# Two transformer blocks in one launch: tokens in four pieces, squares added in pairs, and a new order of the opening

## The diff under test

The tokens come in four transfers of two chunks each, behind the first constants instead of ahead of them. The squares are added in four pairs, each pair is summed over the channels by its own accumulating product, and the additions no longer depend on one another. The spreading of the condition stands behind the first turn_mod, writes banks 2 and 3, and its copies on ScalarE come after the first mod_rows copy; the first projection waits for them. The second condition product (early_mod(1)) stands behind the first projection step, and block 2, the projection's, is loaded second. Elsewhere some pairs of semaphores (y_squares and y_centred, qk_normed and oa_normed) become one each, with the same events counted.

```diff
+TOKEN_PIECES = 4
+OPENING_ORDER = (0, 2, 1, 3, 4)
...
-COND_TURNED = 1
+COND_TURNED = 2
...
+        def mod_turned(n):
+            return S("mod_turned"), n + 1 if n < COND_TURNED - 1 else n + 2
+
-        PREPARED = {"squares_added": 0, "early_mod": KD - 1, "early_coefs": KD}
+        PREPARED = {"squares_added": 0, "early_mod": KD // 2, "early_coefs": KD // 2 + 1}
...
             sp.dma_start(cond, dram["cond"]).then_inc(S("cond_in"), 16)
-            sp.dma_start(tokens, dram["tokens"]).then_inc(S("tokens_in"), 16)
             first = CONST["headones"][0]
             sp.dma_start(consts[:, 0:first], dram["consts"][:, 0:first]).then_inc(S("tables_in"), 16)
+            for n in range(TOKEN_PIECES):
+                part = slice(n * KD // TOKEN_PIECES, (n + 1) * KD // TOKEN_PIECES)
+                sp.dma_start(tokens[:, part, :], dram["tokens"][:, part, :]).then_inc(S("tokens_in%d" % n), 16)
...
-            for b in range(W_OUT):
+            for b in OPENING_ORDER + tuple(range(W_IN, W_OUT)):
...
             pe.wait_ge(S("tables_in"), 16)
-            pe.wait_ge(S("cond_act"), 1)
-            for kc in range(KD):
-                last = mm(bank(kc // 4)[:, kc % 4 * P:(kc % 4 + 1) * P], cond_act[:, kc, 0:1].to_broadcast([P, P]), ident,
-                          start=True, stop=True)
-            last.then_inc(S("mod_turned"), 1)
-            pe.wait_ge(*prepared("squares_added", KD - 1))
-            mm(bank(7), cst("ones"), squares[:, 0, :], start=True, stop=True).then_inc(S("norm_sums"), 1)
+            for n in range(KD // 2):
+                pe.wait_ge(*prepared("squares_added", n + 1))
+                last = mm(bank(7), cst("ones"), squares[:, 2 * n, :], start=n == 0, stop=n == KD // 2 - 1)
+            last.then_inc(S("norm_sums"), 1)
             pe.wait_ge(S("cond_act"), 1)
             early_mod(0)
             turn_mod(0)
-            early_mod(1)
+            for kc in range(KD):
+                last = mm(bank(2 + kc // 4)[:, kc % 4 * P:(kc % 4 + 1) * P], cond_act[:, kc, 0:1].to_broadcast([P, P]),
+                          ident, start=True, stop=True)
+            last.then_inc(S("mod_turned"), 1)
+            pe.wait_ge(S("cond_act"), 3)
             have_block(pe, FIRST_IN)
             first_projection(0)
+            early_mod(1)
+            first_projection(1)
             turn_mod(1)
-            first_projection(1)
             early_mod(2)
...
-                if name == "norm1":
-                    act.wait_ge(S("mod_turned"), COND_TURNED)
-                    for b0 in range(2):
-                        A(cond_rows[:, b0 * 512:(b0 + 1) * 512], bank(b0), ACT.Copy).then_inc(S("cond_act"), 1)
...
-            act.wait_ge(S("tokens_in"), 16)
-            norm("norm1", tokens, squares, KD, TB, 7, root, EPS)
+            norm("norm1", tokens, squares, KD, TB, 7, root, EPS,
+                 wait=lambda c: act.wait_ge(S("tokens_in%d" % (c * TOKEN_PIECES // KD)), 16))
             for n in range(N_ADA):
                 act.wait_ge(S("mod_rows"), n + 1)
...
                 A(mod_rows[:, n % 2, :], bank(4 + n % 2), ACT.Copy).then_inc(S("mod_rows_kept"), 1)
+                if n == 0:
+                    act.wait_ge(S("mod_turned"), COND_TURNED)
+                    for b in range(2):
+                        A(cond_rows[:, b * 512:(b + 1) * 512], bank(2 + b), ACT.Copy).then_inc(S("cond_act"), 1)
...
-            for c in range(1, KD):
+            for c in range(1, KD, 2):
                 dve.wait_ge(S("norm_squares"), c + 1)
-                if c >= 2:
-                    dve.wait_ge(*prepared("squares_added", c - 1))
-                tt(squares[:, 0, :], squares[:, 0, :], squares[:, c, :], ALU.add).then_inc(S("prepared"), 1)
+                tt(squares[:, c - 1, :], squares[:, c - 1, :], squares[:, c, :], ALU.add).then_inc(S("prepared"), 1)
```

More of the change, by code:

```diff
@@ L1193, in _ @@
             for j in range(NJ):
-                pe.wait_ge(S("y_squares"), j + 1)
+                pe.wait_ge(S("y_terms"), j + 1)
                 for half in range(2):
@@ L1316, in rotate_heads @@
                 if 0 <= e < 10:
-                    pe.wait_ge(S("qk_normed"), e + 1)
+                    pe.wait_ge(S("heads_normed"), HEAD_NORMS["qk"] + e + 1)
                     if e >= 2:
@@ L1434, in _ @@
             dense_product("branch_a", lambda kc: oa[:, kc, :], L,
-                          wait_rhs=lambda kc: pe.wait_ge(S("oa_normed"), kc + 1),
+                          wait_rhs=lambda kc: pe.wait_ge(S("heads_normed"), HEAD_NORMS["oa"] + kc + 1),
                           wait_bank=lambda e, j: e.wait_ge(S("branch_a_steps"), 2 * (j + 1)))
@@ L1606, in _ @@
                 if n >= 2:
-                    act.wait_ge(S("mod_turned"), COND_TURNED + n - 1)
+                    act.wait_ge(*mod_turned(n - 2))
                 A(mod_rows[:, n % 2, :], bank(4 + n % 2), ACT.Copy).then_inc(S("mod_rows_kept"), 1)
+                if n == 0:
+                    act.wait_ge(S("mod_turned"), COND_TURNED)
+                    for b in range(2):
+                        A(cond_rows[:, b * 512:(b + 1) * 512], bank(2 + b), ACT.Copy).then_inc(S("cond_act"), 1)
                 for c in (2 * n, 2 * n + 1):
@@ L1830, in _ @@
                 act.wait_ge(*mix_sums("centred", j // 2 * 2 + 2))
-                A(ysq[:, j, :], four_chunks(2)[:, j, :], ACT.Square).then_inc(S("y_squares"), 1)
+                A(ysq[:, j, :], four_chunks(2)[:, j, :], ACT.Square).then_inc(S("y_terms"), 1)
             act.wait_ge(*mix_sums("var", 1))
@@ L1835, in _ @@
             for j in range(NJ):
-                A(y[:, 0, j, :], four_chunks(2)[:, j, :], ACT.Copy, scale=prm("gn_g", j)).then_inc(S("y_centred"), 1)
+                A(y[:, 0, j, :], four_chunks(2)[:, j, :], ACT.Copy, scale=prm("gn_g", j)).then_inc(S("y_terms"), 1)
             norm("norm2", xres, sq2, KD, TX, 7, root, EPS, wait=lambda c: act.wait_ge(S("residual_added"), c + 1))
@@ L2070, in _ @@
                 two = slice(2 * n, 2 * n + 2)
-                dve.wait_ge(S("mod_turned"), COND_TURNED + n + 1)
+                dve.wait_ge(*mod_turned(n))
                 tt(early[:, :, two, :], turned_mod[:, :, two, :], early_b[:, :, two, :], ALU.add)\
@@ L2311, in scale_head @@
                 dve.wait_ge(*mix_sums("factor", j // 2 * 2 + 2))
-                dve.wait_ge(S("y_centred"), j + 1)
+                dve.wait_ge(S("y_terms"), NJ + j + 1)
                 tt(y[:, 0, j, :], four_chunks(6)[:, j, :], y[:, 0, j, :], ALU.mult).then_inc(S("y_scaled"), 1)
@@ L2433, in normed_head @@
                 if e >= 1:
-                    dve.wait_ge(S(name + "_normed"), e)
+                    dve.wait_ge(S("heads_normed"), HEAD_NORMS[name] + e)
                 V_.reciprocal(rs2, rt2).then_inc(S("head_recips"), 1)
@@ L2437, in normed_head @@
                 stt(out=head, in0=head, scalar=gain, in1=rs2, op0=ALU.mult, op1=ALU.mult)\
-                    .then_inc(S(name + "_normed"), 1)
+                    .then_inc(S("heads_normed"), 1)
             for i in range(13):
```

## The computation

```python
def rms_norm(x, g):
    xf = x.astype(jnp.float32)
    y = xf * lax.rsqrt(jnp.mean(xf * xf, axis=-1, keepdims=True) + NORM_EPS)
    return (y * g.astype(jnp.float32)).astype(x.dtype)

def modulate(h, shift, scale):
    return h * (1 + scale) + shift

def first_block(x, c, ctx, c_ctx, ada_w, ada_b, norm1_g, ...):
        mod_x = jax.nn.silu(c) @ ada_w[l] + ada_b[l]
        mod_c = jax.nn.silu(c_ctx) @ ada_w[l] + ada_b[l]
        sh1, sc1, g1, sh2, sc2, g2 = [m[:, None, :] for m in jnp.split(mod_x, 6, axis=-1)]
        sh1c, sc1c, g1c, sh2c, sc2c, g2c = jnp.split(mod_c, 6, axis=-1)
        h = modulate(rms_norm(x, norm1_g[l]), sh1, sc1)
        hc = modulate(rms_norm(ctx, norm1_g[l]), sh1c, sc1c)
        y, yc = token_mixer(h, hc, w_in[l], ...)
        x = x + g1 * y
        h = modulate(rms_norm(x, norm2_g[l]), sh2, sc2)
        x = x + g2 * conv_ffn(h, ffn_w_up[l], ...)
```

## Baseline

| what | before |
|---|---|
| time, median of 3 runs | 1231.81 us (1230.05 to 1234.22) |
| the profiled execution: time, and span of its trace | 1234.84 us, 1233.0 us |
| mean granted TensorE clock | 0.986 |
| busy share PE, DVE, ACT | 94%, 46%, 28% |
| DMA rate in the first three of 40 slices of the page (30.8 us each) | 393, 396, 257 GB/s |
| bytes issued first: cond, params, tokens, first consts, first weight block | 8, 307.5, 2048, 129, 2048 KB |

### Profiler output for the unedited kernel

One profiled execution on the slowest core, in us unless ns is written; L12 is line 12 of the kernel. 1 busy time (PEld: TensorE's weight loads), 2 busy tenths in 40 slices (PEclk: granted clock), 3 DMA queues, 4 the chain that ended last, 5 costly groups with the idle time before them and its releaser, 6 DMA issues.

```text
span 1233.0 us, 23399 instructions
## 1 busy us (share of the span) xinstructions
PE 1158.6 (94%) x10163; PEld 805.4 (65%) x10163; DVE 564.9 (46%) x1134; ACT 340.4 (28%) x782; POOL 128.9 (10%) x177
## 2 busy tenths in 40 slices
PE   5999988788799999999999999999999979999997
PEld 2434877677688888888888887667687743333322
DVE  4389535456556999993142722563162130000101
ACT  4335345455323221111011211444521032111102
POOL 0001644444101001220000000000000010000000
PEclk9999899999899999999999999999999979999999
DMA  9962000000337433344343333111245459999993
GB/s 393 396 257 119 2 20 15 19 12 17 144 146 293 177 137 137 137 144 166 137 167 137 137 137 137 69 69 69 91 195 201 199 191 406 424 421 421 421 422 141
DMA packets 27398, 225.57 MB, mean 183 GB/s; under 512 B 3424, under 2 KB 5600, under 8 KB 6688
## 3 DMA queue, kind: packets, MB, share of 16 engines
q1 hardware_dynamic: 26752, 222.17, 45.8%
q0 software_dynamic: 400, 1.58, 0.4%
q10 hardware_dynamic: 144, 0.31, 0.1%
HBM read 220.91 MB, written 1.05 MB: 180 GB/s over the span
## 4 chain that ended last, share of the span: by engine, by line
PE 86%; DVE 7%; ACT 3%; issue 3%; DMA 1%; SPq 0%; DVEq 0%; ACTq 0%
PE ps L816 35%; PE ps L1515 9%; PE ps L1279 6%; PE ps L1358 5%; PE ps L1563 5%; PE ps L948 4%; PE ps L1525 2%; PE ps L1410 2%; PE ps L950 2%; PE ps L848 1%; PE ps L1492 1%; DVE mem L2108 1%; ACT mem L1627 1%; PE ps L1065 1%; PE ps L1295 1%
## 5 line engine op out<-in xcount | busy, mean ns | idle before, releaser
L816 PE MATMUL ps<-mem 128*128 128x256 f32 (+2 forms) x1952 | 475.7, 400 | 1.6 <-DVE mem L2525 1.0
L816 PEld LDWEIGHTS ps<-mem 128*128 128x128 f32 x1952 | 365.3, 189 | 103.3 <-issue 35.7
L2381 DVE SCALAR_TENSOR_TENSOR mem<-ps,mem 128x189 f32<-128x189 f32 (+2 forms) x352 | 148.2, 431 | 12.2 <-ACT mem L1847 1.4
L948 PE MATMUL ps<-mem 64*64 64x64 f32 (+1 forms) x2176 | 101.2, 235 | 19.4 <-DVE mem L2123 5.1
L1515 PE MATMUL ps<-mem 128*34 128x512 f32 x512 | 112.6, 593 | 0.0
L948 PEld LDWEIGHTS ps<-mem 64*64 64x64 f32 x2176 | 85.6, 136 | 33.9 <-issue 11.0
L950 PE MATMUL ps<-mem 64*64 64x64 f32 (+1 forms) x2176 | 100.0, 235 | 4.2 <-issue 4.2
L1627 ACT ACTIVATE mem<-ps 128x512 f32<-128x512 f32 (+4 forms) x110 | 68.0, 639 | 96.5 <-PE ps L950 72.5
L950 PEld LDWEIGHTS ps<-mem 64*64 64x64 f32 x2176 | 85.0, 135 | 5.3 <-issue 5.2
L1515 PEld LDWEIGHTS ps<-mem 128*34 128x34 f32 x512 | 29.6, 112 | 80.0 <-issue 79.8
L1279 PE MATMUL ps<-mem 128*128 128x256 f32 x352 | 76.6, 378 | 0.0
(11 more groups left out here) (319 smaller groups left out, 1260.4 us busy)
## 6 DMA issues: line engine op xcount, KB each, us to landing
mem<-experts SPq DMA_DIRECT2D x96, 1024.0 KB, 14.8
mem<-weights SPq DMA_DIRECT2D x44, 2048.0 KB, 8.4
mem<-late_ada SPq DMA_DIRECT2D x16, 1024.0 KB, 5.1
mem<-weights SPq DMA_DIRECT2D x3, 1536.0 KB, 6.6
mem<-tokens SPq DMA_DIRECT2D x1, 2048.0 KB, 8.0
mem<-mem SPq DMA_DIRECT2D x32, 64.0 KB, 2.1
mem<-consts SPq DMA_DIRECT2D x1, 1519.0 KB, 16.8
out<-mem SPq DMA_DIRECT2D x2, 512.0 KB, 2.9
```

What stands on the lines that cost most here:

```text
L816: last = mm(bank(j % banks)[:, 0:nn], w[:, kc, c * P:(c + 1) * P], rr(kc), start=kc == 0, stop=kc == KD - 1)
L948: mm(out[hp, 0, j], lhs[hp, 0, j], rhs[hp, 0, j], start=True, stop=True)
L2381: n(stt(out=o, in0=src[:, r0 + dy:r1 + dy, c0 + dx:c1 + dx], scalar=prm("ffn_conv", tap * 2 * NG + j), in1=o, op0=ALU.mult, op1=ALU.add))
```

## Forecast, written ahead of the run

The prediction took the first projection step's start, plus whatever is put behind it, to set the end. Terms 3.7 + 1.5 - 2.0 - 1.9 gave 1.3 us gained of 1231.8; likeliest 1230.5 us, range 1227.3 to 1234.0.

## Timing with the edit

The kernel needs nearly the same time, 0.37% more.

The changed kernel takes 1237.57 us, the median of 12 runs (1232.82 to 1242.32), against 1232.90 us in 12 runs of the kernel before. The ratio is 1.0037, 95% interval 1.0024 to 1.0050: slower by 3.0 to 6.2 us. Forecast were 1230.5 us and a range of 1227.3 to 1234.0. The profiled execution took 1236.57 us with a span of 1234.8 us, only 1.8 us over the span before (1233.0 us); one profile of each shows part of the difference. A ratio is estimated from the single times, with three executions of 1719 to 6583 us left out, and is not the quotient of the medians.

The account below looks back on a forecast made before the run.

Parts of the forecast that it names:

- the first condition product would start 3.7 us earlier, at 14.2 us: TensorE's opening: the first condition product starts near 14.2 us instead of 17.88, once its weight block is there.
- The tokens land at about 9.1 us as before: Token load in the opening: four pieces arrive as late as one transfer, at about 9.1 us, with the same bytes ahead.
- the first weight block, forecast for 14: Load queued behind the tokens: 2 MB at roughly 400 GB/s puts the first condition block at about 14 us.
- the last norm product ends near 13 us: Norm sum in the opening: squares and pair sums keep up with the transfer, ending near 13 us instead of 17.95.
- The other terms: Opening, besides the earlier start: short condition product plus 1.5 us, spread and copies minus 2.0, second condition product minus 1.9.
- short form: First condition product: with TensorE busy since about 7 us, 1.92 us like its second twin instead of 3.44, gaining 1.5.
- Spread and copies between first turn and first step: Opening: a spread of about 2 us and 1.09 us copies now precede the first projection, costing 2.0 us.
- The second product behind the step: Opening: the second condition product, 1.92 us, moves behind the first projection step, costing 1.9 us.
- the first term: The sum's 3.7 us gain from starting the first condition product near 14.2 us instead of 17.88.
- Reordered loads should not bite: Weight block loads: the changed order was expected to do no harm; no size in us was given.
- The renamed semaphores keep the order of waits: Semaphores: the renaming was expected to leave the order of waits unchanged; no size in us was given.
- The strongest way to the other side: Opening: slow product and spread, 3.44 and 3.79 us, lose about 2 us, giving 1234 us; no separate chance given.

## Afterwards

### Why the prediction was wrong

**The main cause: the opening ends 2.8 us later.** Its end is taken as the start of the first lora product, the first product behind the first projection. That start was 51.15, 51.85 and 51.56 us in three profiles with the changed opening (one of them with 12 repeated waits of TensorE taken out behind it) and 49.26, 48.34 and 48.45 us in three with the opening before (as it was, with merged semaphores alone, with three products more): means of 51.52 and 48.68. That is 2.8 of the 4.7 us measured (3.0 to 6.2). In every profile the shift against the first profile of the kernel before is the same, to 0.01 us, at 100 us as at the opening's end, as the prediction had it: the start of the first projection step, plus what is put behind it, sets what follows. The times follow it among kernels with equally many TensorE instructions ahead of the stretch from 130 to 330 us, most clearly among the six without additional ones. In the table, "12 more" is for kernels with 12 such instructions more than before; an end is from one profile, and a ratio is uncertain by 0.001 to 0.002:

| kernel | opening's end, us | ratio |
|---|---|---|
| before, tokens in four transfers | 48.25 | 0.9989 |
| before, merged semaphores | 48.34 | 0.9992 |
| before | 49.26 | 1 |
| changed, second condition product ahead, 12 waits fewer | 50.07 | 1.0013 |
| changed, spread first, 12 waits fewer | 50.38 | 1.0020 |
| changed, 12 waits fewer | 51.56 | 1.0029 |
| 12 more: before, three products more | 48.45 | 1.0017 |
| 12 more: changed, second condition product ahead | 49.17 | 1.0021 |
| 12 more: changed, spread first | 49.63 | 1.0044 |
| 12 more: changed | 51.15, 51.85 | 1.0037, 1.0041 |

The six without the 12 instructions stand in the order of their openings' ends; the four with them do not quite, and lie higher at a like end. Putting only the second condition product back ahead of the first projection step, with its block, brought the opening's end to 49.17 us and the ratio from 1.0037 to 1.0021, though these two intervals overlap.

**The step that failed: the first condition product would start 3.7 us earlier, at 14.2 us.** It started at 17.29, 0.6 us earlier (0.2 and 1.5 in the two other profiles with the changed opening). Two arrivals were mis-sized, and in the first profile both come at the same time.
- "The tokens land at about 9.1 us as before, since the bytes ahead of them are the same." They landed at 12.24 us: four transfers of 512 KB moved 282 GB/s between 3 and 9 us where one of 2 MB moved 411. ScalarE's squares ended at 13.42 us in both kernels, and the first weight block, forecast for 14, landed at 17.16 (14.38 before). The Trainium skill's page "DMA: Bandwidth & Descriptors", section "Measured (HBM→SBUF, 128 partitions, SWDGE, issued from GpSimd)", advises transfers of 1 MiB or more; these traces agree in direction, in a queue of SyncE. Size, row length and number of transfers changed together here, so which of them costs the rate is not shown. The four transfers alone, in the kernel before, moved 362 GB/s and cost the first block 1 us (15.44).
- "By my estimate the last norm product ends near 13 us." It ended at 17.18. The four products, which replaced one, took the slow form, 6.67 / 8 = 0.83 us a pass, and filled TensorE from 10.51 us on; the prediction had TensorE busy since about 7. With the spread in front of them a product took 1.12 us instead of 1.67; the first condition product then started at 16.00, held by its weights.

Of the two the weights bind. In all six other profiles with four pieces and paired additions the norm products were done first, and the condition product waited another 0.2 to 2.2 us for the first block.

**The other terms came out, one of them only against the slowest profile of the opening before.** The first condition product took its short form, 1.93 us instead of 3.44: 1.5 gained. In two other profiles of the opening before it took 2.50 and 2.64 us, so on average 0.9 was to be had. Spread and copies between first turn and first step cost 1.9 us (the turn began 2.13 us earlier, the step only 0.19; forecast 2.0). The second product behind the step cost 1.85 us on the chain (forecast 1.9). With the first term as measured the sum is 0.6 + 1.5 - 1.9 - 1.9, a loss of 1.7 where 1.3 us of gain were forecast, and 1.89 us is what the two first profiles show. So the new order paid a fixed price in advance for a gain that hung on two arrivals, and they did not come.

**"Reordered loads should not bite" was right:** neither the first projection step nor the second condition product waited for a block in the three profiles. **"The renamed semaphores keep the order of waits" was right too:** with them alone the kernel took 0.9992 (0.9980 to 1.0003).

**The strongest way to the other side was the wrong one.** It named slow forms of the condition product and the spread, for a loss of about 2 us; those were short, 1.92 to 1.93 and 2.03 us in the three profiles. That the opening lost about as much is luck. The slow products were the norm's, which the sum had left without a price.

**What the opening does not explain, 1.9 us or so, is not settled.** The prediction let the opening set the end and looked at nothing behind it. One candidate is the place of TensorE's code, with the 12 instructions more. With and without them in four pairs, the ratios were 1.0037 and 1.0029 (changed kernel), 1.0021 and 1.0013 (second product ahead), 1.0044 and 1.0020 (spread first), 1.0017 and 1 (kernel before with three products more). All four go the same way, by 1 to 3 us, but each pair's intervals overlap. Together they average 0.0014, 1.8 us, by an estimate from their intervals 0.4 to 3.1 us. TensorE's stalls at one place in each 256 of its instructions (the blocks in which its code is loaded) point the same way: from 130 to 356 us those over 0.6 us add up to 9.7 to 14.1 us in five profiles with the 12 instructions (mean 11.5) and to 7.8 to 11.5 us in six without (mean 9.6). That speaks for the candidate and does not prove it: the ranges overlap, and between 100 and 400 us single profiles with the instructions lose from -1.7 to +4.9 us on the first profile of the kernel before, those without from -1.7 to +1.2. Falls of the clock are the other candidate and likewise no proof: the granted clock fell for 3.4 us between 190 and 260 us in some profiles with the 12 instructions and in some without.

### What to carry to other kernels

Work that is moved behind a start that should come earlier is paid for in full; the earlier start comes only if everything that it waits for comes earlier too, so list these arrivals (here squares, norm products, first weight block) and take the last. Cutting a load into pieces is also a change to all loads queued behind it: price the transfer's rate and the next blocks' landing, not only the first piece. When several products replace one while TensorE has just begun to work, price them in the slow form that the profile shows there. And price a stretch by several profiles: the same opening ended at 48.3 to 49.3 us in three of them.

### What was not expected of the hardware

- From 3 to 9 us, four transfers of 512 KB (4 KB a partition) in a row moved 254 to 368 GB/s in eight profiles (282 in the changed kernel's first, 362 alone), one of 2 MB 402 to 418 GB/s in three.
- The clock column reads 1.00 from 3 to 9 us, before TensorE's first product, and in the first products' stretch too, though these took 0.83 us a pass where the same took 0.56 us with TensorE busy from 4.15 us. Durations, not this column, tell of the first microseconds.
- TensorE's idle 2 us ahead of the first projection step came with a fall of the granted clock to 0.50 (1.2 GHz) in three of five profiles, for 3.4 us in two and 6.8 us in one, and the step took 3.36, 4.08 and 4.60 us instead of 2.39. In the two others the clock stayed at 1.00. One of these and one of the three are of the very same kernel.
- Stalls of TensorE that no semaphore explains, the longest of 4.2 us, stood at one place in each 256 instructions from 130 to 356 us, in all eleven profiles, though the kernels' code differs. Stalls ("issue") on the chain of the kernel before, and then of the changed kernel (start us, us, what):

```profile
181.20 0.82 issue
...
239.83 1.32 issue
...
327.61 3.96 issue
```

```profile
188.84 1.33 issue
...
241.35 1.68 issue
```
